# Layer 0's output projection cut in quarters, the low parts of its weights on two engines, and an fp32 quarter in the small experts' down pieces

### What does this kernel compute?

```python
def swiglu(x, w_gate, w_up, w_down):
    return (jax.nn.silu(x @ w_gate) * (x @ w_up)) @ w_down

def even_layer(x, ...):
    ...
    mix = jnp.concatenate([out_a.reshape(Bn, S, A_Q), out_b.reshape(Bn, S, B_Q)], axis=-1)
    x = layer_norm(ALPHA * x + mix @ w_out, ln1_g, ln1_b)
    return layer_norm(ALPHA * x + swiglu(x, ffn_gate, ffn_up, ffn_down), ln2_g, ln2_b)

def moe_swiglu(x, router, w_gate, w_up, w_down):     # D_FF = 2816, 8 experts
    ...
    for e in range(N_EXPERTS):
        y = y + combine[:, e:e + 1] * swiglu(xt, w_gate[e], w_up[e], w_down[e])
    return y.reshape(x.shape)
```

### What was edited?

Layer 0: the first tokens' projection is issued in four quarters (four of the eight 128-row blocks of `w_out` each, columns 0 to 511 first) in the last four pipeline steps. POOL subtracts blocks 0 to 3 of `w_out`, DVE blocks 4 to 7, in the pipeline steps 9 to 12. ACT asks for the norm parameters when the last scores are made, casts the first gate-and-up pieces in the steps after it, and runs a throwaway Sqrt before the norm. DVE subtracts for those pieces before it adds the projection to `x`, not after the first norm. Small experts: the down piece is cast and subtracted in 1536 of its 2048 columns; for the last 512 one fp32 product on the raw weights takes the place of the two fp32r products. The big experts and the dense SwiGLU keep theirs.

```diff
+SPLIT_DN = 3 * HALF
+        WO_P = KD // 2
@@ gpsimd
-                if i >= 4:
+                if 4 <= i < 4 + WO_P:
                     k = i - 4
                     pool.wait_ge(wo_hi_made, k + 1)
                     nc.gpsimd.tensor_tensor(w_out_lo[:, k, :], w_out[:, k, :], w_out_hi[:, k, :].bitcast(F32),
-                                            ALU.subtract).then_inc(wo_lo_made, 1)
+                                            ALU.subtract).then_inc(wo_lo_p, 1)
@@ scalar
+            def hi_dn(slot, which, buf, count, free, size=DN):
...
+                copy(dn_hi[which][:, buf * DN:buf * DN + size], dn[slot][:, 0:size]).then_inc(hi_made, 1)
@@ scalar, loop over the pipeline steps i
+                if i == N0:
+                    act.wait_ge(at[0]["scores"], N0)
+                    ln_params(0, "l0_ln1_g", "l0_ln1_b")
+                if i in (N0 + 1, N0 + 2):
+                    ffn_hi_up(0, i - N0 - 1)
+            nc.scalar.activation(ske[:, 0, 0:1], rowvalid, ACT.Sqrt)
...
-            ln_params(0, "l0_ln1_g", "l0_ln1_b")
-            ffn_hi_up(0, 0)
-            ffn_hi_up(0, 1)
@@ scalar, vector: expert
-                        moe_hi_dn(e, q - 1)
+                        moe_hi_dn(e, q - 1, small[q - 1])
-                        moe_lo_dn(e, q - 1, last)
+                        moe_lo_dn(e, q - 1, last, small[q - 1])
@@ vector, loop over the pipeline steps i
+                if 5 + WO_P <= i < 5 + KD:
+                    k = i - 5
+                    dve.wait_ge(wo_hi_made, k + 1)
+                    low(w_out_lo[:, k, :], w_out[:, k, :], w_out_hi[:, k, :]).then_inc(wo_lo_v, 1)
@@ vector
+            for h in range(2):
+                lo_up(0, ffn_up_hi[h], h, ffn_up_part(0, h))
             for tt in range(TT):
                 out_add(outp[0], lambda n: n + 1, tt, OUT0_BANK)
                 layer_norm(0, x, tt)
-                if tt == 0:
-                    lo_up(0, ffn_up_hi[0], 0, ffn_up_part(0, 0))
-                    lo_up(0, ffn_up_hi[1], 1, ffn_up_part(0, 1))
@@ tensor
-            def out_proj0(tt, half):
+            def out_proj0(tt, half, first, n):
...
-                pe.wait_ge(wo_lo_made, KD)
...
-                for k in range(KD):
+                for k in range(first, first + n):
+                    if tt == 0 and half == 0:
+                        pe.wait_ge(wo_lo_p if k < WO_P else wo_lo_v, k % WO_P + 1)
...
-                if i in (N0 + 1, N0 + 2):
-                    out_proj0(0, i - N0 - 1)
-            out_proj0(1, 0)
+                if i >= N0:
+                    out_proj0(0, (i - N0) // 2, (i - N0) % 2 * WO_P, WO_P)
+            out_proj0(1, 0, 0, KD)
             pe.wait_ge(lnx[0]["x"], 1)
             transposes(0, x, 0)
-            out_proj0(1, 1)
+            out_proj0(1, 1, 0, KD)
@@ tensor, down_products2
                         c = s * D + half * HALF
+                        if c >= SPLIT_DN:
+                            last = mm(ps[banks + half][:, :], hTh[:, buf, s, :].bitcast(F32), dn[slot][:, c:c + HALF],
+                                      start=(first and s == 0), stop=(final and s == 1))
+                            continue
```

More of the change, by code:

```diff
@@ L308, in build @@
         mix_hi_made, mix_lo_made = sem("mix_hi_made"), sem("mix_lo_made")
-        wo_hi_made, wo_lo_made = sem("wo_hi_made"), sem("wo_lo_made")
+        wo_hi_made, wo_lo_p, wo_lo_v = sem("wo_hi_made"), sem("wo_lo_p"), sem("wo_lo_v")
         gates_exp, gates_made = sem("gates_exp"), sem("gates_made")
@@ L735, in pt_copy, with layer_norm_sd, ln_params, hi_up @@
                 copy(pT[:, i % 2, 2:4, 0:nk, :], src).then_inc(a["pt_a"], 1)
+            def layer_norm_sd(i, tt):
+                act.wait_ge(lnx[i]["var"], tt + 1)
+                sd = rstd[:, tt:tt + 1]
+                nc.scalar.activation(sd, sd, ACT.Sqrt).then_inc(lnx[i]["sd"], 1)
+            def ln_params(i, g, b):
+                act.dma_start(lnp[:, 0, :], to_all(t[g], D)).then_inc(ld_lnp, 16)
+                act.dma_start(lnp[:, 1, :], to_all(t[b], D)).then_inc(ld_lnp, 16)
+            def hi_up(slot, dst, h, count, free, free_h):
+                act.wait_ge(gu_loaded[slot], 16 * count)
+                if free is not None:
+                    act.wait_ge(gu_used if free_h else gu_first_used, free)
+                copy(dst[:, :], gu[slot][:, h * DN:(h + 1) * DN]).then_inc(hi_made, 1)
+            def hi_dn(slot, which, buf, count, free, size=DN):
+                act.wait_ge(dn_loaded[slot], 16 * count)
+                if free is not None:
+                    act.wait_ge(dn_used, free)
+                copy(dn_hi[which][:, buf * DN:buf * DN + size], dn[slot][:, 0:size]).then_inc(hi_made, 1)
+            def ffn_hi_up(c, h):
+                hi_up(c % 2, ffn_up_hi[(2 * c + h) % 4], h, c // 2 + 1, c - 1 if c >= 2 else None, h)
             for i in range(N0 + SUM):
@@ L873, in moe_hi_up, with moe_hi_dn @@
                       NC * (e + 1) + n // 2 + 1, n % 2)
-            def moe_hi_dn(e, q):
+            def moe_hi_dn(e, q, small=False):
                 c = q % NC
                 hi_dn(DN_SLOT[c], 1, c % 2, loads(DN_SLOT, e + q // NC, c),
-                      NC + moe_buffer_chunks(e, q))
+                      NC + moe_buffer_chunks(e, q), SPLIT_DN if small else DN)
             def moe_raw_step(e, q):
@@ L1299, in lo_up, with lo_dn @@
                 low(gu_lo[slot][:, cols], gu[slot][:, cols], hi[:, :]).then_inc(lo_made, 1)
-            def lo_dn(slot, which, buf, count):
+            def lo_dn(slot, which, buf, count, size=DN):
                 dve.wait_ge(hi_made, count)
-                low(dn_lo[slot][:, :], dn[slot][:, :], dn_hi[which][:, buf * DN:(buf + 1) * DN]).then_inc(lo_made, 1)
+                low(dn_lo[slot][:, 0:size], dn[slot][:, 0:size], dn_hi[which][:, buf * DN:buf * DN + size])\
+                    .then_inc(lo_made, 1)
             def ffn_hTl_step(q):
@@ L1459, in moe_lo_up, with moe_lo_dn @@
                 lo_up(UP_SLOT[q % NC], moe_up_hi[HI_BUF[2 * (q % NC) + h]], h, moe_up_part(e, q, h))
-            def moe_lo_dn(e, q, last=False):
-                lo_dn(DN_SLOT[q % NC], 1, q % NC % 2, moe_dn_part(e, q, last))
+            def moe_lo_dn(e, q, last=False, small=False):
+                lo_dn(DN_SLOT[q % NC], 1, q % NC % 2, moe_dn_part(e, q, last), SPLIT_DN if small else DN)
             def moe_hTl_step(e, q):
@@ L1799, in compressed @@
                 last.then_inc(cmp_pe, 1)
-            def out_proj0(tt, half):
+            def out_proj0(tt, half, first, n):
                 tok, cols = slice(tt * P, (tt + 1) * P), slice(half * HALF, (half + 1) * HALF)
                 pe.wait_ge(mix_lo_made, 8 if tt else 6)
-                pe.wait_ge(wo_lo_made, KD)
                 if tt == 0 and half:
                     pe.wait_ge(at[0]["biased"], 4 * N0)
-                for k in range(KD):
+                for k in range(first, first + n):
+                    if tt == 0 and half == 0:
+                        pe.wait_ge(wo_lo_p if k < WO_P else wo_lo_v, k % WO_P + 1)
                     last = three(ps[OUT0_BANK[2 * tt + half]][:, :], xTh[:, k, tok], mixT_lo[:, k, tok],
                                  w_out_hi[:, k, cols], w_out_lo[:, k, cols], k == 0, k == KD - 1)
-                last.then_inc(outp[0], 1)
+                if first + n == KD:
+                    last.then_inc(outp[0], 1)
             def out_proj(i, tt):
```

### Where does the old version spend its time?

How to read it: one execution, slowest core, us unless ns; L and a number is a source line. 1 busy time by engine, 2 the same in 40 slices (tenths; PEclk the granted TensorE clock), 3 DMA queues, 4 the chain that set the end, 5 groups by cost and what they waited for, 6 DMA issues and landing times.

```text
span 1297.2 us, 15819 instructions
## 1 busy us (share of the span) xinstructions
PE 1159.1 (89%) x5608; PEld 929.0 (72%) x5608; DVE 953.1 (73%) x1129; ACT 745.6 (57%) x853; POOL 55.5 (4%) x72
## 2 busy tenths in 40 slices
PE   6977799999979896899999999999899899889883
PEld 5954578888768745788788788788677677677762
DVE  4466364445336536888988888988999999999995
ACT  3356243443302514676676677677678787788781
POOL 0038000000001300000000000000000000000000
PEclk9978899999979895999999999999999999999997
DMA  9450236655350420697887987977989999899870
GB/s 358 152 227 1 98 130 246 245 237 229 122 227 2 162 99 33 227 402 301 365 367 308 392 339 305 422 305 308 426 334 382 384 381 382 346 426 388 336 331 35
DMA packets 43950, 348.95 MB, mean 269 GB/s; under 512 B 5264, under 2 KB 11760, under 8 KB 18416
## 3 DMA queue, kind: packets, MB, share of 16 engines
q1 hardware_dynamic: 38592, 334.93, 63.7%
q10 hardware_dynamic: 5296, 13.24, 2.9%
HBM read 347.08 MB, written 1.07 MB: 268 GB/s over the span
## 4 chain that ended last, share of the span: by engine, by line
PE 62%; DVE 17%; issue 8%; ACT 6%; DMA 4%; POOL 1%; DVEq 0%; ACTq 0%; SPq 0%
PE ps L1628 14%; PE ps L1630 14%; PE ps L1629 14%; DVE gu_lo L1031 8%; PE ps L1609 6%; DVE dn_lo L1031 2%; PE ps L1863 2%; ACT moe_dn_hi L656 2%; PE ps L1864 2%; DMA W<-in_l_w_out 2%; ACT moe_up_hi L656 2%; DVE W L1517 1%; PE ps L2050 1%; DMA dn<-in_l_exp_down 1%; ACT W L694 1%
## 5 line engine op out<-in xcount | busy, mean ns | idle before, releaser
L1031 DVE TENSOR_TENSOR gu_lo<-gu,moe_up_hi 128x2048 fp32r<-128x2048 f32 x176 | 402.3, 2286 | 36.8 <-ACT moe_up_hi L656 36.3
L656 ACT CAST moe_up_hi<-gu 128x2048 fp32r<-128x2048 f32 x176 | 336.5, 1913 | 0.1
L1031 DVE TENSOR_TENSOR dn_lo<-dn,moe_dn_hi 128x2048 fp32r<-128x2048 f32 x88 | 201.2, 2286 | 12.2 <-ACT moe_dn_hi L656 12.0
L1863 PE MATMUL ps<-moe_up_hi,xg_hi 128*128 128x512 f32 x352 | 147.0, 418 | 39.9 <-DVE gu_lo L1031 36.0
L656 ACT CAST moe_dn_hi<-dn 128x2048 fp32r<-128x2048 f32 x88 | 168.8, 1919 | 10.1 <-PE ps L1630 7.0
L1628 PE MATMUL ps<-moe_up_hi,xg_hi 128*128 128x512 f32 x352 | 140.1, 398 | 9.9 <-DVE gu_lo L1031 7.6
L1864 PE MATMUL ps<-gu_lo,xg_hi 128*128 128x512 f32 x352 | 140.4, 399 | 0.0
L1630 PE MATMUL ps<-moe_up_hi,xg_lo 128*128 128x512 f32 x352 | 138.0, 392 | 0.0
L1629 PE MATMUL ps<-gu_lo,xg_hi 128*128 128x512 f32 x352 | 137.9, 392 | 0.0
L656 ACT CAST hT_hi<-ps 128x256 fp32r<-128x256 f32 x66 | 24.6, 373 | 189.1 <-PE ps L2017 98.4
L1863 PEld LDWEIGHTS ps<-moe_up_hi,xg_hi 128*128 128x128 f32 x352 | 67.6, 192 | 75.1 <-DVE gu_lo L1031 57.4
(11 more groups left out here) (272 smaller groups left out, 2024.8 us busy)
## 6 DMA issues: line engine op xcount, KB each, us to landing
gu<-in_l_exp_gate_up SPq DMA_DIRECT2D x88, 2048.0 KB, 12.8
dn<-in_l_exp_down SPq DMA_DIRECT2D x88, 1024.0 KB, 12.4
gu<-in_l_ffn_gate_up SPq DMA_DIRECT2D x11, 2048.0 KB, 9.4
dn<-in_l_ffn_down SPq DMA_DIRECT2D x11, 1024.0 KB, 4.8
W<-in_l_w_out ACTq DMA_DIRECT2D x2, 4096.0 KB, 17.8
W<-in_l_w_in SPq DMA_DIRECT2D x4, 1608.0 KB, 12.9
W<-in_l_w_cols SPq DMA_DIRECT2D x5, 1024.0 KB, 12.3
gu<-in_l_cmpk_w SPq DMA_DIRECT2D x1, 2048.0 KB, 17.8
```

The lines of the kernel that those rows point to most:

```text
L656: return nc.scalar.copy(dst, src)
L1031: return v.tensor_tensor(dst, src, hi.bitcast(F32), ALU.subtract)
L1863: mm(dst, x_both(k), high[h][:, k % 4 * HALF:(k % 4 + 1) * HALF], start=(k == 0), stop=False)
```

### How fast was the old version?

| what | value |
|---|---|
| time, median of 3 | 1298.79 us (1297.54 to 1300.82) |
| the profiled execution's own time, its span | 1299.05 us, 1297.2 us |
| busy in the span: PE, DVE, ACT, POOL | 89%, 73%, 57%, 4% |
| 128x2048 subtraction on DVE, mean | 2286 ns |
| 128x2048 cast on ACT, mean | 1913 to 1919 ns |
| 128x1024 subtraction for `w_out_lo` on POOL, median of 8 | 2360 ns |
| DVE busy, 100 to 110 us and 110 to 120 us | 8.87 us, 6.93 us |
| PE busy, 110 to 120 us and 120 to 130 us | 7.86 us, 6.01 us |
| first half of the projection's first tokens starts on PE | 127.92 us |
| one fp32r product of 512 columns in the chain, full clock | 0.23 us |
| 13 fp32 products of 512 columns, layer 1's projection, full clock | 5.75 us |
| norm parameters of layer 0 asked for by ACT; norm goes on at | 145.02 us; 155.68 us |
| DMA busy in the stretches at full pace, 1000 to 1200 us | 97 to 99% at 404 to 447 GB/s |

### Faster or slower?

New time over old: 0.9847, so faster.

The changed kernel takes 1279.61 us (median of 4, 1278.92 to 1280.27) where the kernel before took 1299.80 us in the same comparison: 0.9847 of the time, 95% interval 0.9834 to 0.9859, 20.2 us less. The profiled executions have spans of 1278.0 and 1297.2 us.

A forecast was written before the change was run, and what follows sets the result against it. The prediction took VectorE, 95% busy, to set the small experts' pace, with the DMA limit just under it after the change. It summed 19 us there and 12 us in layer 0 to 31 us: 1268 us, range 1259 to 1280.

The forecast's parts named there:

- 19 from the small experts: Small experts: 0.43 us gained a chunk over 44 chunks, 19 us, less than VectorE's full saving of 25 us.
- 12 from layer 0: End of layer 0's attention: two waits go, against added VectorE subtractions; net gain 12 us.
- The forecast's two waits: End of layer 0's attention: TensorE's 4.0 us for GpSimd's last low part, the norm's 6.8 us for parameters; both should go.
- partly hidden behind products: Layer 0: 4.6 us of gate-and-up subtractions now ahead of the residual add, partly hidden behind products.
- TensorE pays nothing for the fp32 product: Small experts: one fp32 product, 0.44 us, replaces two fp32r products of 0.23 us each, at no cost to TensorE.
- VectorE's saving comes through up to the limit of the loads: Small experts: VectorE saves 0.57 us a chunk, of which 0.43 us counted; loads need 7.5 us, VectorE then 7.6 us.
- The case for a slower kernel: DMA holds the small experts' pace, both 4.6 us costs land on layer 0's path: near 1307 us; chance of slower 0.03.
- The share of 92 to 93%: Small experts: DMA engines already busy 92 to 93% at 385 GB/s, so not all of VectorE's saving was expected.

### Why the direction was right and the forecast gain half too large

The prediction gave 1268 us: 31 us of gain, 19 from the small experts and 12 from layer 0. The kernel took 1279.6 us, which lies just inside its range of 1259 to 1280, for 20.2 us of gain. The main cause of the measured gain is layer 0: with that part alone the kernel took 1286.9 us, 12.7 us under before. The small experts' part added 7.3 us where 19 were counted, and that is where the forecast went wrong.

**Layer 0: 12 us forecast, 12.7 us measured.** The forecast's two waits were read rightly: those of 4.0 us for GpSimd's last low part and of 6.8 us for the norm's parameters are gone from the trace. The values of the last attention unit end on TensorE at 137.7 us instead of 145.0 us, since the projection starts at 123.1 us instead of 127.9 us and its last quarter comes after those values. The granted clock from 128 to 145 us is 1.00 where it was 0.86, which is worth about 2.4 us there (an estimate, 17 us times 0.14) and is a term that the forecast did not have. The wait for the parameters was not gained whole: VectorE now makes the gate-and-up low parts (4.5 us) in the same place, ahead of the residual add. The forecast counted that as partly hidden behind products, and a part was: it put the end of the norm off by 3.0 us, from 145.6 to 148.6 us. But the rest cost more than its length. With only that order put back, the kernel took 1275.3 us, 4.3 us less, as TensorE's 2.6 us wait for the norm went and a stretch at half clock behind it. The rest of the layer's change then gave 17.0 us (12.7 and 4.3, from two runs, taken to add up), where the forecast had counted at most 16.6 (12 and 4.6). The forecast did not split its 12 us further and left the clock out, so that its sum fits to 0.7 us is in part luck. Its parts (the quarters, the low parts on two engines, the early parameters, the early Sqrt) were not run one by one, so how the 17.0 us divide among them stays open. VectorE's four low parts of `w_out` took 1.22 us each, where the forecast had 1.15.

**"TensorE pays nothing for the fp32 product": this is the step that failed.** It read 13 fp32 matmul records of 512 columns in 5.75 us, 0.44 us each, as 13 products. They are halves of products. The same projection has 32 products of 512 columns in the code (8 blocks, 2 halves, 2 token tiles), and its row in the trace before counts 64:

```profile
L1609 PE MATMUL ps<-W,xT x80: 172/592/667, 452.1 to 484.0; 128*128 128x512 f32 x64, 128*128 128x8 f32 x16
```

So one fp32 product takes 0.86 us, against 0.46 us for the two fp32r products it replaced: TensorE gets 0.40 us a chunk more, 17.6 us in 44 chunks. The Trainium skill, "FP8 and Floating Point Precision", section "TensorE Precision Notes", states that true fp32 takes four passes through the array. The trace agrees roughly: 0.86 us is 3.7 times the 0.23 us of an fp32r product of the same size. Of those 17.6 us, 6.0 reach the time: with the cut kept and the fp32 product replaced by two fp32r products the kernel took 1273.7 us. TensorE's busy share between 1000 and 1200 us shows it as well, 88 or 89% before and 92% after.

**"VectorE's saving comes through up to the limit of the loads": the second term that was too large.** VectorE's piece did shrink by 0.54 us (2287 to 1751 ns; forecast 0.57). But even with the fp32 product's cost away, the cut gave 13.3 us, not the 19 counted. The forecast cut the saving down for the loads: it reckoned 7.5 us for those of a chunk at full DMA share, against 7.6 us for VectorE. (It took a chunk for 8.2 us; 24 pieces in 200 us make 8.3, and 349.0 us for 43 chunks 8.1.) The limit was not the loads. With a quarter of each small down piece not loaded, and the fp32 product away, the small experts took 335.6 us against 335.7 us. What shows in the traces is a ring of three engines, each waiting for the next. VectorE waits for ScalarE's cast of the next half piece; that cast stands behind a Silu, which waits for TensorE's products; and those wait for VectorE's low part. In three small experts VectorE's wait for the cast is 1.9 us with the down pieces uncut, and 10.7 us with the cut and no fp32 product: VectorE gets to its next piece before the cast is made. The Trainium skill, "TensorE: Matmul & The Clock Gate", section "Architectural detail: the array is 16× 32×32, not 1× 128×128", says that ScalarE and VectorE take their instructions strictly in order. The trace agrees: in the changed kernel ScalarE idles 64.5 us in three small experts at the Silu while the next cast stands behind it. With the cast ahead of the Silu in 6 of 11 steps of each small expert, the kernel took 1276.5 us, 3.1 us less. That shows the ring holds part of the missing gain; that it holds all of it was not shown, as ScalarE then waited for loads and down products instead.

Not even the 13.3 us are all VectorE's saving. With layer 0's part alone, three of the four small experts have a stretch of about 3.4 us in which TensorE runs at half clock behind a wait of 2.2 us; with the cut, whether the fp32 product is there or not, none has. Compared with the expert that has no such stretch, by the time from its third product of gate and up to the fourth, these three lose 0.3, 0.7 and 0.3 us, so about 1.3 us of the 13.3 us, and of the 7.3 us as well, are the clock (an estimate). The forecast had no such term.

**The forecast of the rivals.** The case for a slower kernel, in which the DMA engines hold the present pace, was contradicted: with the cut and without the fp32 product the kernel took 13.3 us less than with the down pieces uncut, all bytes loaded, and loading a quarter less of each small down piece changed the small experts' time by 0.1 us. The share of 92 to 93% was a sign of how much there is to load, not of who waits: none of the changed kernel's waits of 1.4 us or more in three small experts is for a load.

### What carries over to other kernels?

Before an operation is priced from a group of records, count the records against the calls in the code; here an fp32 product is two records, and reading one as the whole made a cost of 0.40 us a chunk vanish. When the fullest engine, at 95%, gives up work while another already stands at 88%, do not expect the whole saving: here 13.3 of 24 us with nothing put on the other, and 7.3 us with 0.40 us put on it. And work moved into a gap is free only up to the wait that closed the gap: once the parameters came early, the 4.5 us in front of the add put the norm off by 3.0 us and cost 4.3 us of time.

### What did the runs show of the hardware?

One fp32 product of 128x128 by 128x512 stands in the trace as two records and takes 0.86 us at full clock, an fp32r product of that size 0.23 us.

Where two engines wait on each other, extra work on one is neither added whole nor hidden whole. The same 0.40 us a chunk on TensorE, 17.6 us in all, cost 3.1 us of time with VectorE at its full work and 6.0 us with VectorE's work cut; in small experts without a stretch at half clock it was 1.1 and 1.4 us an expert, of 4.4 us put on TensorE. The cut gave 13.3 us without that load on TensorE and 10.4 us with it (1290.02 less 1279.61), of 24 us taken from VectorE.

Nearly the same wait does not always bring the same clock. In the kernel before, TensorE waited 2.2 us near the start of each of the four small experts. Behind three of the waits its granted clock was 0.50 for about 3.4 us, behind the fourth it stayed at 1.00.

In the kernel with the cut and without the fp32 product, DMA engines with a busy share of 0.95 at 394 GB/s showed in none of the waits of 0.5 us or more in three small experts, and taking their share down to 0.89 left the time of the small experts as it was (335.7 and 335.6 us).
